# Conditioning slabs in bursts of four and a five-chunk input projection in a decoder layer

**Profiler page.** The page is one execution under the profiler, slowest core; times in us unless marked ns, Lnnn a source line. Parts: engine busy times, 40 slices in busy tenths (PEclk is TensorE's granted clock), DMA queues, the critical chain, the costliest instruction groups (busy, mean ns, idle before and its releaser), DMA issues.

```text
span 1509.0 us, 28958 instructions
## 1 busy us (share of the span) xinstructions
PE 1403.2 (93%) x11330; PEld 1291.7 (86%) x11330; DVE 836.3 (55%) x1313; ACT 569.4 (38%) x811; POOL 107.2 (7%) x249
## 2 busy tenths in 40 slices
PE   6999999998677998799999999999999999999992
PEld 4888888886346898688899999999999999999992
DVE  2455564445653476645466654566666444756555
ACT  3622232224141343734344433344444333444433
POOL 1000000003011000001101000010101000101001
PEclk9999999999798999899999999999999999999996
DMA  9989999996887545287554545454545555453631
GB/s 381 336 314 365 320 327 325 324 326 244 301 298 281 198 139 194 89 314 253 173 189 147 179 162 167 154 173 160 169 165 164 170 159 162 154 179 105 210 98 63
DMA packets 89804, 325.62 MB, mean 216 GB/s; under 512 B 10621, under 2 KB 10621, under 8 KB 89472
## 3 DMA queue, kind: packets, MB, share of 16 engines
q1 hardware_dynamic: 81792, 294.69, 56.7%
q0 software_dynamic: 6928, 24.87, 4.5%
q10 hardware_dynamic: 1008, 4.98, 0.8%
HBM read 318.83 MB, written 5.67 MB: 215 GB/s over the span
## 4 chain that ended last, share of the span: by engine, by line
PE 84%; DMA 6%; DVE 4%; ACT 3%; issue 1%; SPq 0%; POOLq 0%; ACTq 0%; POOL 0%; DVEq 0%
PE ps L386 26%; PE ps L388 25%; PE ps L387 24%; PE ps L402 5%; DMA ada<-w_ada 3%; DMA KV<-values 1%; DMA KV<-keys 1%; DMA raw<-w_in 1%; ACT xT L951 1%; DVE wL L1058 1%; PE ps L631 1%; PE ps L545 1%; DVE xT L1409 1%; DVE xT L1408 1%; PE ps L598 0%
## 5 line engine op out<-in xcount | busy, mean ns | idle before, releaser
L1058 DVE TENSOR_TENSOR wL<-raw,wH 128x1024 fp32r<-128x1024 f32 (+1 forms) x376 | 450.1, 1211 | 412.1 <-ACT wH L795 410.4
L795 ACT ACTIVATE wH<-raw 128x1024 fp32r<-128x1024 f32 (+1 forms) x376 | 392.0, 1050 | 667.9 <-PE ps L388 656.1
L386 PE MATMUL ps<-hL,wH 128*128 128x288 f32 x2016 | 610.0, 303 | 17.9 <-DVE hL L1430 8.3
L388 PE MATMUL ps<-hH,wH 128*128 128x288 f32 x2016 | 599.7, 297 | 0.0
L387 PE MATMUL ps<-hH,wL 128*128 128x288 f32 x2016 | 590.3, 293 | 0.0
L386 PEld LDWEIGHTS ps<-hL,wH 128*128 128x128 f32 x2016 | 380.8, 189 | 58.8 <-issue 49.3
L387 PEld LDWEIGHTS ps<-hH,wL 128*128 128x128 f32 x2016 | 386.2, 192 | 0.0
L388 PEld LDWEIGHTS ps<-hH,wH 128*128 128x128 f32 x2016 | 380.2, 189 | 0.0
L386 PE MATMUL ps<-ffL,wH 128*128 128x288 f32 x688 | 205.1, 298 | 2.6 <-ACT U L984 2.6
L387 PE MATMUL ps<-ffH,wL 128*128 128x288 f32 x688 | 203.6, 296 | 0.0
L388 PE MATMUL ps<-ffH,wH 128*128 128x288 f32 x688 | 203.1, 295 | 0.0
(11 more groups left out here) (206 smaller groups left out, 944.5 us busy)
## 6 DMA issues: line engine op xcount, KB each, us to landing
ada<-w_ada SPq DMA_DIRECT2D x188, 512.0 KB, 5.7
raw<-w_up SPq DMA_DIRECT2D x168, 512.0 KB, 3.5
raw<-w_down SPq DMA_DIRECT2D x84, 512.0 KB, 3.4
raw<-w_in SPq DMA_DIRECT2D x80, 512.0 KB, 7.0
raw<-w_out SPq DMA_DIRECT2D x32, 512.0 KB, 3.6
KV<-keys POOLq DMA_DIRECT2D x16, 512.0 KB, 6.7
KV<-values POOLq DMA_DIRECT2D x16, 512.0 KB, 6.7
kvT<-proj POOLq DMA_DIRECT2D x1, 2304.0 KB, 10.0
```

The source lines that it names most:

```text
L386: nc.tensor.matmul(out, wH[:, w:w + P], rhs_lo(kk), start=start, stop=False)
L388: mm = nc.tensor.matmul(out, wH[:, w:w + P], rhs_hi(kk), start=False, stop=stop)
L795: nc.scalar.activation(wH[:, o:o + cols], raw[:, o:o + cols], ACT.Copy).then_inc(hi_done, 1)
L1058: vec_tt(wL[:, o:o + cols], raw[:, o:o + cols], wH[:, o:o + cols].bitcast(F32), ALU.subtract).then_inc(split_done, 1)
```

**Timings so far.**

- median of three runs: 1513.02 us
- the profiled execution's own time: 1510.71 us
- its span in the profile: 1509.0 us
- TensorE matmul busy (PE): 1403.2 us, 93%
- VectorE busy (DVE): 836.3 us, 55%
- ScalarE busy (ACT): 569.4 us, 38%
- DMA, mean over the span: 216 GB/s
- last product matmul of the input projection: about 361 us into the span
- the up projection's rounds with conditioning slabs: about 612 to 744 us

**Computes.**

```python
mod = jnp.dot(jax.nn.silu(c), p['w_ada']) + p['b_ada']
shift1, scale1, gate1, shift2, scale2, gate2 = jnp.split(mod[:, None, :], 6, axis=-1)
h = x * (1 + scale1) + shift1
proj = jnp.dot(h, p['w_in'])
...
x = layer_norm(ALPHA * x + gate1 * jnp.dot(mixed, p['w_out']), p['ln1_g'], p['ln1_b'])
h = x * (1 + scale2) + shift2
up = jnp.dot(h, p['w_up'])
...
y = layer_norm(ALPHA * x + gate2 * ff, p['ln2_g'], p['ln2_b'])
```

**Change tried.** The input projection goes in chunks of 2, 2, 4, 4 and 4 K tiles (still 80 slabs). The parts of `h` lie in eight places used in rotation, and the rest of those two buffers is the second half of a conditioning ring of eight. The second conditioning unit is halved in size and the sixth doubled. Conditioning slabs come in bursts of four: after product slabs 2, 5, 8, 11, 14, 16 and then after every second or third slab; in the up projection four after every fourth slab. Four K tiles of x are loaded at first instead of two, and the rest is requested at slab 7.

```diff
@@ -60,7 +60,7 @@
 AHEAD = 3
 IN_GROUPS = 10
 
-CHUNKS = [(0, 2), (2, 4), (6, 4), (10, 6)]
+CHUNKS = [(0, 2), (2, 2), (4, 4), (8, 4), (12, 4)]
 IN_SLABS = [(c, g, half) for c, (_, nk) in enumerate(CHUNKS) for g in range(IN_GROUPS) for half in range(nk // 2)]
 IN_N = len(IN_SLABS)
 
...
@@ -89,21 +89,30 @@
 A_GATE, A_UP = 128, 160
 G1, SH2, SC2, G2 = 32, 48, 64, 80
 HALF = 8
-
-
-MOD_UNITS = [(0, HALF, 0, 16), (8, 16, 2, 18), (24, 16, 6, 22), (40, 16, SH2, SH2 + 4), (56, 16, 10, 26), (72, HALF, 14, 30),
+ADA_RING, BURST = 8, 4
+
+
+MOD_UNITS = [(0, HALF, 0, 16), (8, HALF, 2, 18), (16, 16, 4, 20), (32, 16, 8, 24), (48, 16, SH2, SH2 + 4), (64, 16, 12, 28),
              (80, 16, SH2 + 8, SH2 + 12), (96, 16, SC2, SC2 + 4), (112, 16, SC2 + 8, SC2 + 12)]
 Q_GATE, Q_UP = 9, 11
-PARTS = {1: (1, 2), 2: (3, 4), 4: (5, 6), 5: (7,)}
+PARTS = {1: (1,), 2: (2, 3), 3: (4, 5), 5: (6, 7)}
+
+BURSTS = [2, 5, 8, 11, 14, 16] + [19 + 5 * k // 2 for k in range(24)]
+H_SLOTS = 8
 
 
 def ada_through(i):
 
-    return HALF if i < 0 else HALF + 2 * min(i + 1, 8) if i < 10 else min(24 + (i - 9) * 8 // 5, A_GATE)
+    return HALF + BURST * sum(b <= i for b in BURSTS)
+
+
+def ada_turn_of(a):
+
+    return a // ADA_RING if a < A_GATE else A_GATE // ADA_RING + (a - A_GATE) // RING
 
 
 UNIT_END = {q: min(i for i in range(-1, IN_N) if ada_through(i) >= a + n) for q, (a, n, _, _) in enumerate(MOD_UNITS) if q}
-TURN_AT = {UNIT_END[q] + (q > 1): q for q in UNIT_END}
+TURN_AT = {UNIT_END[q] + 1: q for q in UNIT_END}
 
 
 V_ADA, V_G1, V_B1, V_NA, V_NB, V_G2, V_B2, V_CONV = 0, 96, 112, 128, 136, 144, 160, 176
...
@@ -215,7 +224,8 @@
         Vn, o_vn = place("Vn", [SAMP, 1024])
         VAs, o_vas = place("VAs", [SAMP, 1024])
         mix, _ = place("mix", [P, 32 * ROWS], F32R, over=o_proj)
-        adaX, _ = place("adaX", [P, 4 * 1024], over=o_proj + 4 * 24 * ROWS)
+        adaX, _ = place("adaX", [P, 2 * 1024], over=o_h + 4 * H_SLOTS * ROWS)
+        adaY, _ = place("adaY", [P, 2 * 1024], over=o_hl + 4 * H_SLOTS * ROWS)
         H32, _ = place("H32", [P, 4 * ROWS], over=o_v)
         hot, _ = place("hot", [BUCKETS + 1, REL_N], over=o_vn)
         rbias, _ = place("rbias", [BUCKETS + 1, HEADS], over=o_vn + 1568)
...
@@ -356,6 +365,12 @@
 
             return v.rearrange("p k (n t) -> p k n t", t=TOK)
 
+        def ada_slot(slot):
+
+            t = (ada, ada, ada, ada, adaX, adaX, adaY, adaY)[slot]
+            o = (slot % 4 if slot < 4 else slot % 2) * 1024
+            return t[:, o:o + 1024]
+
         def mix_hi(k):
 
             return tile(mix, 16 + k if k < 8 else k)
...
@@ -397,33 +412,31 @@
                 if k == 0:
                     pe.wait_ge(adaS_ready, copies)
                 pe.wait_ge(ada_in[slot], turn * 16 + 16)
+                src = ada_slot(slot)
                 for c in range(4):
-                    o = slot * 1024 + 256 * c
                     mm = nc.tensor.matmul(ps[32 * c:32 * c + 32, bank, 0:256], cT[:, 32 * k:32 * k + 32],
-                                          ada[:, o:o + 256], start=(k == 0), stop=(k == ADA_STEPS - 1))
+                                          src[:, 256 * c:256 * (c + 1)], start=(k == 0), stop=(k == ADA_STEPS - 1))
                 mm.then_inc(ada_used, 1)
 
-            def ada_half_slab(buf, o, j, bank):
-
+            def ada_half_slab(slot, turn, j, copies, bank):
+
+                if j == 0 and copies:
+                    pe.wait_ge(adaS_ready, copies)
+                pe.wait_ge(ada_in[slot], turn * 16 + 16)
+                src = ada_slot(slot)
                 for kk in range(2):
                     k = 2 * j + kk
                     for c in range(4):
                         mm = nc.tensor.matmul(ps[32 * c:32 * c + 32, bank, 0:P], cT[:, 32 * k:32 * k + 32],
-                                              buf[:, o + 512 * kk + P * c:o + 512 * kk + P * (c + 1)], start=(k == 0), stop=(k == ADA_STEPS - 1))
+                                              src[:, 512 * kk + P * c:512 * kk + P * (c + 1)], start=(k == 0), stop=(k == ADA_STEPS - 1))
                 mm.then_inc(ada_used, 1)
 
             def ada_next(a):
 
                 q = max(u for u in range(len(MOD_UNITS)) if MOD_UNITS[u][0] <= a)
                 first, n, _, _ = MOD_UNITS[q]
-                bank, k = 5 + q % 2, a - first
-                if n == HALF:
-                    if k == 0:
-                        pe.wait_ge(adaS_ready, q - 1)
-                    pe.wait_ge(ada_in[a % RING], (a // RING - 1) * 16 + 16)
-                    ada_half_slab(ada, (a % RING) * 1024, k, bank)
-                else:
-                    ada_slab(a % RING, a // RING - 1, k, max(q - 1, 0), bank)
+                step = ada_half_slab if n == HALF else ada_slab
+                step(a % ADA_RING, ada_turn_of(a), a - first, max(q - 1, 0), 5 + q % 2)
 
             def ada_turn(copies, job, it=0, per=0, blocks=2, bank=7):
 
...
@@ -435,12 +448,8 @@
 
 
             pe.wait_ge(c_silu, 1)
-            for j in range(4):
-                pe.wait_ge(ada_in[j], 16)
-                ada_half_slab(ada, j * 1024, j, 5)
-            for j in range(4):
-                pe.wait_ge(adaX_in[j], 16)
-                ada_half_slab(adaX, j * 1024, 4 + j, 5)
+            for a in range(HALF):
+                ada_next(a)
             pe.wait_ge(small_in, 16 * 2)
             ada_turn(0, ("turn", 0), blocks=1)
 
...
@@ -450,7 +459,7 @@
                 if g == 0:
                     pe.wait_ge(h_ready, k // 2 + 1)
                 banks = [(4 * g + t) % 5 for t in range(4)]
-                products(i, i, lambda kk: tile(hH, k + kk), lambda kk: tile(hL, k + kk), banks, half == 0, half == nk // 2 - 1,
+                products(i, i, lambda kk: tile(hH, (k + kk) % H_SLOTS), lambda kk: tile(hL, (k + kk) % H_SLOTS), banks, half == 0, half == nk // 2 - 1,
                          taking=lambda t: take(pe, ("in", c, 4 * g + t), banks[t]))
                 for a in range(ada_through(i - 1), ada_through(i)):
                     if a == MOD_UNITS[2][0]:
...
@@ -661,9 +670,9 @@
                     pe.wait_ge(h2_ready, j // 2 + 1)
                     products(s + j, i0 + j, lambda kk: tile(hH, 2 * j + kk), lambda kk: tile(hL, 2 * j + kk),
                              banks, j == 0, j == 7, taking=lambda t: take(pe, (job, banks[t]), banks[t], it, per))
-                    if units is not None:
-                        k = i0 + j
-                        ada_slab(k % RING, units * 4 + ((A_UP + k) // RING - 1), k, units + Q_UP)
+                    if units is not None and j % BURST == BURST - 1:
+                        for k in range(i0 + j - BURST + 1, i0 + j + 1):
+                            ada_slab(k % RING, units * 4 + ada_turn_of(A_UP + k), k, units + Q_UP)
 
             def after_loop(banks, per, iterations):
                 for bank in banks:
...
@@ -718,32 +727,28 @@
                 sp.dma_start(raw[:, slot * SLAB:slot * SLAB + cols], src).then_inc(raw_in[slot], 16)
 
             def load_ada(a, slot):
-                if isinstance(a, int) and a < HALF + RING:
-                    sp.wait_ge(ada_used, a - HALF + 1)
-                else:
+                if not isinstance(a, int) or a >= A_GATE + RING:
                     sp.wait_ge(ada_used, a - RING + 1)
+                elif a >= ADA_RING:
+                    sp.wait_ge(ada_used, a - ADA_RING + 1)
                 src = io["w_ada"][bass.ds(a, 1), :, :].rearrange("a p c -> (a p) c") if not isinstance(a, int) else io["w_ada"][a, :, :]
-                sp.dma_start(ada[:, slot * 1024:(slot + 1) * 1024], src).then_inc(ada_in[slot], 16)
-
-            for a in range(4):
-                sp.dma_start(ada[:, a * 1024:(a + 1) * 1024], io["w_ada"][a, :, :]).then_inc(ada_in[a], 16)
-            for a in range(4):
-                sp.dma_start(adaX[:, a * 1024:(a + 1) * 1024], io["w_ada"][4 + a, :, :]).then_inc(adaX_in[a], 16)
+                sp.dma_start(ada_slot(slot), src).then_inc(ada_in[slot], 16)
+
+            for a in range(HALF):
+                load_ada(a, a)
             for s in range(RING):
                 load(s, io["w_in"], s, s)
             issued = HALF
             for i in range(-1, IN_N):
-                upto = min(ada_through(i - 2) + RING, A_GATE)
+                upto = min(ada_through(i - 2) + (BURST if i < 2 else ADA_RING), A_GATE)
                 for a in range(issued, upto):
-                    load_ada(a, a % RING)
+                    load_ada(a, a % ADA_RING)
                 issued = max(issued, upto)
                 s = i + 5
                 if s < S_OUT:
                     load(s, io["w_in"], s, s % RING)
                 elif s < S_OUT + RING:
                     load(s, io["w_out"], s - S_OUT, s % RING)
-            for a in range(issued, A_GATE):
-                load_ada(a, a % RING)
             for k in range(24):
                 load_ada(A_GATE + k, k % RING)
             for s in range(S_OUT + 4, S_UP[0]):
...
@@ -809,21 +814,20 @@
```

(28 more changed lines are left out.)

**After the run.** The kernel now needs 1.6% less time.

The changed kernel takes 1490.23 us (median of four executions, 1487.4 to 1492.35) against 1513.88 us before (four executions, 1512.95 to 1517.09): a ratio of 0.9839, 95% interval 0.9816 to 0.9862, or 23.65 us less.

A forecast was written before the change was run, and what follows sets the result against it. The prediction took TensorE to set the time where the change acts. Input projection 15.5, up projection 8.7 and start 2.5, less 1 for loading x and 3 for transfers, made 22.7 us saved: 1490.3 us, range 1483 to 1502.

The forecast's parts named there:

- Main cause: TensorE, input and up projection: each insertion of conditioning slabs costs 0.36 us besides 0.42 us a slab, so fewer insertions save time.
- The price of one insertion: Conditioning slabs between product slabs on TensorE: 0.36 us an insertion besides 0.42 us a slab; four together 2.04 us.
- the term of the input projection: Input projection: 120 slabs inserted at 30 places instead of 73, 15.5 us gone.
- The up projection: First two rounds of the up projection: 32 singles (25.0 us) become 8 bursts (16.3 us), 8.7 us gone.
- The price for transfers: Bursts need four slabs at once from DMA that must move about 5% more per us: 3 us set against the gain.
- The start: Start of the kernel: 2 to 3 us gained from stalls, about 1 us given back by loading more x first.
- eight fewer conditioning slabs during the first ten product slabs: Start of the kernel: fewer conditioning slabs wanted early, a reason for taking 2 to 3 us from the stalls.
- The stage between them is untouched and shifts: Stage between input projection and up projection: claimed to be unchanged and only to shift in time.
- The way to a slower kernel: In-order DMA queue keeps TensorE waiting 0.8 us at each of 38 bursts, about 1519 us; chance of slower 0.03.

**Why the prediction was right in its sum, and which of its terms were not.**

The prediction was 1490.3 us, the time is 1490.23. That is luck in part. Five of its terms were off by 1 to 4 us, in both directions; in the two traces they add up to 19.7 us where 22.7 were predicted. The medians stand 23.65 us apart (20.9 to 27.9 by the interval of the ratio), and the kernel before came out at 1513.88 us and not at the 1513.02 that the prediction started from.

- **Main cause.** The prediction said that each insertion of conditioning slabs between product slabs costs TensorE 0.36 us beside 0.42 us a slab, so that 67 insertions fewer are worth 24.2 us. That is the cause of the outcome, shown three ways: with all insertions put back and everything else of the change kept, the kernel took 1509.79 us, 19.6 of the 23.65 us; with 30 insertions put back in the input projection it took 1501.05 us, 10.8 us more; with 24 put back in the up projection 1495.86 us, 5.6 us more. The cost comes from the change between the full array and groups of 32 columns: the next weights are not loaded early across it, while float32 transposes put between the same products on the full array cost 0.115 us for one and 0.225 us for two, with nothing for the insertion itself. The idle time ahead of product weight loads went from 49.3 to 21.6 us, and back to 49.1 us with the insertions.
- **The price of one insertion** was set from a single, 0.36 us. In the input projection it measured 0.33 us: 14.15 us over 43 insertions when its bursts became the pairs and singles of before, 9.9 us over 30 when they became pairs, so the term of the input projection was 14.15 us, not 15.5. A burst of four cost 2.065 us where 2.04 were expected.
- **The up projection** was put at 8.7 us. 24 insertions gave 8.3 us, of which 1.2 us went into a longer wait for split weights just after the first burst (3.03 us against 1.80 with singles): 7.0 us. The prediction saw no such wait; it had 3 us for "DMA and VectorE in all" and placed none of it here.
- **The price for transfers**, 3 us, wasn't paid where it was expected. In the input projection TensorE waited for no transfer between its first and last product, though the rate rose from 320 to 332 GB/s in one stretch and from 327 to 343 in a later one, and 40 more accumulations on VectorE held nothing up. With only four slabs requested ahead instead of eight the kernel took 1491.28 us: the transfers had room even then. This term was pessimistic.
- **The start** was put at 2 to 3 us gained and 1 us given back. The first product came 0.56 us later, and from there chunks, ring and loading order took 3.9 us from the input projection without any burst (338.83 to 334.94 us). Waits of 2.6 us that disappeared (1.1 for conditioning slabs, 1.0 for a bank, 0.5 for a copy) are the part that the trace names; 1.3 us isn't followed. The evidence used for this term was misread: of the 10.2 us waited for conditioning slabs, 9.0 lie after the input projection. Its "eight fewer conditioning slabs during the first ten product slabs" holds for the first eight product slabs (8 instead of 16); over ten it is 12 instead of 16.
- **"The stage between them is untouched and shifts"** is the step that failed in the traces. From the last product of the input projection to the first of the up projection the changed kernel took 256.21 us against 252.05. Nearly all of it, 4 us, lies before the second sum of squares. Busy time there by stretch, columns span of the stretch, PE, PEld, DVE, ACT, POOL, granted clock, DMA share, GB/s, before

```profile
361.00:524.40 163.40, 122.08 (x1197) 90.29 (x1198) 85.64 (x185) 51.65 (x92) 29.14 (x53) 0.90 0.76 273
```

and after

```profile
343.50:510.90 167.40, 125.58 (x1197) 92.84 (x1198) 85.61 (x185) 51.55 (x92) 29.25 (x53) 0.88 0.75 266
```

The same matmuls are busy 3.5 us longer at a mean granted clock of 0.88 instead of 0.90, so more of them ran at 1.2 GHz instead of 2.4. TensorE's waits in the whole middle add up to about 48 us in both. The two lowest 10 us of the clock in the kernel before, 0.57 and 0.61:

```profile
381.00:391.00 10.00, 5.37 (x40) 3.39 (x40) 9.39 (x12) 0.30 (x1) 0.00 (x0) 0.57 1.02 360
401.00:411.00 10.00, 6.58 (x52) 3.42 (x55) 4.42 (x18) 3.08 (x3) 0.00 (x0) 0.61 0.64 240
```

and in the changed kernel, 0.67 and 0.50, the lower level throughout:

```profile
363.50:373.50 10.00, 5.38 (x35) 2.84 (x34) 9.15 (x12) 0.30 (x1) 0.00 (x0) 0.67 0.99 359
383.50:393.50 10.00, 7.76 (x57) 5.53 (x54) 2.58 (x11) 2.40 (x2) 0.00 (x0) 0.50 0.78 301
```

Between 343.5 and 373.5 us TensorE of the changed kernel had been busy only 5.4 to 5.8 of each 10 us, with waits between; but in the kernel before it was the same (5.4 to 5.8 between 361 and 391 us), so this does not explain the difference. Whether the change makes the clock worse there or whether it differs by chance from execution to execution isn't settled: each kernel has one trace. What speaks for the change is that the three kernels with bursts of four in the input projection have the three longest middles (254.10, 255.21 and 256.21 us) and the three without the shortest (252.05, 252.57 and 253.58). What speaks for chance is that the medians stand 23.65 us apart, 4 us more than the traces; the profiled execution of before was a quick one (1510.71 us, median 1513.88).

The way to a slower kernel, 0.8 us of waiting for data at each burst, didn't occur: TensorE waited for no transfer in the input projection, nor in the first two rounds of the up projection.

**What to carry to other kernels.**

Where matmuls on the full array and matmuls in column groups alternate on a busy TensorE, count the changes between them and not only the work: measure one insertion and two together between neighbours that run without a gap, and the difference from twice the single is what grouping saves (here 0.33 to 0.36 us each; the bursts were worth 19.6 of 1513 us, 1.3%). Look for it in the idle time ahead of weight loads with no releaser; the matmul row shows no gap there, since matmuls overlap. Before building a deeper ring for bursts, try whether requests one burst ahead are enough; here they were.

**What the runs showed of the hardware that was not expected.**

- Weight loads for the full array run under earlier matmuls, but not across a change to 32-column groups or back: idle of 0.16 us on the way in and 0.41 us on the way out, at each of the changes looked at closely, with the data long there.
- A change of type alone does not stop them. Float32 transposes on the full array, between float32r products, had their weights loaded early on both sides and cost 0.115 us for one and 0.225 us for two; conditioning slabs, float32 in column groups, cost 0.78 us for one and 1.20 us for two. From float32 transposes on the full array to float32 matmuls in column groups the load was idle for 0.17 us. The Trainium skill, page "TensorEngine Tiling (Array Packing)", section "Key Properties", says that changing the tiling mode drains TensorE; the trace agrees, with 0.16 us idle on the way in and 0.41 us on the way out.
- The DMA engines moved 343 GB/s at a share of 0.92 where the kernel before had moved 327 at 0.92, and 332 at 0.90 where it had moved 320 at 0.91: the busy share says little about what is still to be had.
